# An expert stage's combine as two rounded products, with the gate weight moved to the middle rows

## The edit

The combine's left side becomes the plain 0/1 selection, and y is held as two rounded parts, `y_hi` (a rounding copy by ACT) and `y_lo` (the rest, a subtraction by VectorE), each of which gets a product of its own. The gate weight is applied earlier, when the middle rows are made: `slot_gates` finds the weight of every slot of a quad by eight small products, and `scalar_tensor_tensor` multiplies it in. ACT copies both column halves of y, and VectorE subtracts in both. Some buffers change place: midT moves into the ring's tensor, pickT into `terms_r`, `y_lo` into two pieces over other tensors.

```diff
@@ -158,8 +162,11 @@
         quads_i = sb("quads_i", [P, 5], i32)
         slot_no = sb("slot_no", [P, BLOCKS, SLOTS])
         pick = sb("pick", [P, TT, QUAD, SLOTS], f32r)
-        pick_w = sb("pick_w", [P, TT, QUAD, SLOTS])
-        pickT = sb("pickT", [P, TT, P])
+        slots_r = under("slots_r", [P, TT, QUAD + 1, SLOTS])
+        bias_rw = sb("bias_rw", [P, TT * (QUAD + 1) * SLOTS])[:, 0:KT * E]
+        pickT = terms_r[:, TERMS - 1, :].rearrange("p (t c) -> p t c", t=TT)
+        weight_q = sb("weight_q", [P, TT, QUAD + 1, 2], f32r)
+        gate_slots = sb("gate_slots", [P, QUAD])
 
 
         h_hi = terms_r[:, 0:16, :].rearrange("p (t b) (a n) -> p t (b a) n", t=TT, a=2)
...
@@ -170,12 +177,17 @@
             return h[:, t, g * 1024:(g + 1) * 1024].rearrange("p (n c) -> p c n", c=8)
 
         xgT = conv[:, :, :].rearrange("p k (i s) -> p k i s", i=QUAD)
-        rows_r = under("rows_r", [P, D])
-        y_all = sb("y", [P, D])
-        y = y_all[:, :]
-        bias_rw = pick_w[:, :, :, :].rearrange("p t i s -> p (t i s)")
+
+        y_hi = sb("y_hi", [P, D], f32r)
+        rows_r = y_hi
+
+        def y_lo(rows, cols):
+
+            part = y_lo_parts[cols.start // 1024]
+            return part[rows, cols.start % 1024:cols.start % 1024 + cols.stop - cols.start]
+
         act_sb, mid = u[:, 0, 0:256], u[:, 1, 0:256]
-        midT = par[:, 0:256].rearrange("p (c s) -> p c s", c=2)
+        midT = ring_xT[:, (RING + 2) * 2048:(RING + 2) * 2048 + 256].rearrange("p (c s) -> p c s", c=2)
 
         result = ring[:, 0:TT, :]
         wd_end = wd.rearrange("e (f p) n -> e p f n", p=P)
...
@@ -879,8 +894,10 @@
                     if n_is(n, 1):
                         act.wait_ge(rows_ps, 2)
                     half = slice(q % 2 * SLOTS, (q % 2 + 1) * SLOTS)
-                    nc.scalar.activation(y[half, 0:1024], ps_y[0:SLOTS, :, :].rearrange("p b n -> p (b n)"), ACT.Copy
-                                         ).then_inc(y_sb[0], 1)
+                    for g in range(2):
+                        nc.scalar.activation(y_hi[half, g * 1024:(g + 1) * 1024],
+                                             ps_y[g * SLOTS:(g + 1) * SLOTS, :, :].rearrange("p b n -> p (b n)"),
+                                             ACT.Copy).then_inc(y_hi_s, 1)
 
             act.wait_ge(cols_s, 64)
             copy_x(0)
...
@@ -900,16 +917,16 @@
             act.wait_ge(add_ps, 16 * last + 8)
             for c in range(4):
                 act.wait_ge(end_ps, c + 1)
-                nc.scalar.activation(y[SLOTS:P, c * 512:c * 512 + 256], ps_y[0:SLOTS, c % 2, 0:256], ACT.Copy
-                                     ).then_inc(end_y[0], 1)
+                for g in range(2):
+                    nc.scalar.activation(y_hi[SLOTS:P, c * 512 + g * 256:c * 512 + (g + 1) * 256],
+                                         ps_y[g * SLOTS:(g + 1) * SLOTS, c % 2, 0:256], ACT.Copy).then_inc(end_hi, 1)
                 if c == 1:
                     act.wait_ge(gain2_s, 16)
...
@@ -1215,6 +1233,9 @@
                 done(nc.vector.scalar_tensor_tensor(out=weight[:, t, :], in0=hot[:, 1, t, :],
                                                     scalar=gates[:, 1, t:t + 1], in1=weight[:, t, :],
                                                     op0=ALU.mult, op1=ALU.add))
+            done(nc.vector.tensor_copy(weight_r[:, :, :, 0], weight[:, :, :]))
+            done(nc.vector.tensor_tensor(weight_r[:, :, :, 1], weight[:, :, :], weight_r[:, :, :, 0].bitcast(f32),
+                                         ALU.subtract))
 
             def add_rows(adds, banks, skip_last=False):
 
...
@@ -1245,10 +1266,11 @@
                     adds = 16 * i - 8 if not ends else last_adds
                 dve.wait_ge(picked_s, i + 1)
                 wait(dve, pT_ps, 2 * i)
-                nc.vector.tensor_tensor(
-                    pick_w[:, :, :, :], pick[:, :, :, :].bitcast(f32),
-                    weight[:, :, ds(expert_of(QUAD * i), QUAD)].rearrange("p t (i o) -> p t i o", o=1)
-                    .broadcast_to([P, TT, QUAD, SLOTS]), ALU.mult).then_inc(weighted, 1)
+                nc.vector.tensor_copy(slots_r[:, :, 1:QUAD + 1, :], pick[:, :, :, :].bitcast(f32)).then_inc(weighted, 1)
+                quad_w = weight_r[:, :, ds(expert_of(QUAD * i), QUAD), :].bitcast(f32)
+                nc.vector.tensor_copy(slots_r[:, :, 0, :], pick[:, :, QUAD - 1, :].bitcast(f32)).then_inc(weight_q_s, 1)
+                nc.vector.tensor_copy(weight_q[:, :, 1:QUAD + 1, :], quad_w).then_inc(weight_q_s, 1)
+                nc.vector.tensor_copy(weight_q[:, :, 0, :], quad_w[:, :, QUAD - 1, :]).then_inc(weight_q_s, 1)
                 if not ends:
                     pick_slots(i + 1)
                 for q in range(QUAD):
...
@@ -1257,10 +1279,20 @@
                     combines = q % 2 == 0 and not (q == 0 and isinstance(i, int))
                     if ends and q == 2:
                         add_rows(16 * i, range(0, 2))
+                    if q == 0:
+                        dve.wait_ge(gates_ps, i + 1)
+                        lower, upper = slice(0, SLOTS), slice(SLOTS, P)
+                        for dst, src in ((gate_slots[lower, 0:QUAD - 1], ps_gates[lower, 1:QUAD, 0, :]),
+                                         (gate_slots[lower, QUAD - 1:QUAD], ps_gates[lower, 0:1, 0, :]),
+                                         (gate_slots[upper, :], ps_gates[upper, :, 1, :])):
+                            nc.vector.tensor_reduce(dst, src, AX.X, ALU.add).then_inc(gates_sb, 1)
+                        dve.wait_ge(gates_sb, 3 * i + 3)
                     dve.wait_ge(act_done, n + 1)
                     wait(dve, midT_ps, n)
                     up = 256 - q % 2 * 256
-                    nc.vector.tensor_tensor(mid, act_sb, ps_gu[:, up:up + 256], ALU.mult).then_inc(mid_done, 1)
+                    nc.vector.scalar_tensor_tensor(out=mid, in0=act_sb, scalar=gate_slots[:, q:q + 1],
+                                                   in1=ps_gu[:, up:up + 256], op0=ALU.mult, op1=ALU.mult
+                                                   ).then_inc(mid_done, 1)
                     if combines:
                         add_rows((adds, 16 * i)[q // 2], range(2 if ends and q == 2 else 0, 4),
                                  skip_last=ends and q == 2)
...
@@ -1278,12 +1310,15 @@
                                               ).then_inc(pT_sb, 1)
                     if q == QUAD - 1 and ends:
                         break
-                    chunk_used(dve, DOWN_END, n + 1)
                     wait(dve, add_ps, 8 * pair)
-                    if n_is(n, 1):
-                        dve.wait_ge(rows_ps, 2)
-                    nc.vector.tensor_copy(y[q % 2 * SLOTS:(q % 2 + 1) * SLOTS, 1024:2048],
-                                          ps_y[SLOTS:P, :, :].rearrange("p b n -> p (b n)")).then_inc(y_sb[1], 1)
+                    half = slice(q % 2 * SLOTS, (q % 2 + 1) * SLOTS)
+                    for g in range(2):
+                        cols = slice(g * 1024, (g + 1) * 1024)
+                        dve.wait_ge(y_hi_s, 2 * n + g + 1)
+                        ins = nc.vector.tensor_tensor(
+                            y_lo(half, cols), ps_y[g * SLOTS:(g + 1) * SLOTS, :, :].rearrange("p b n -> p (b n)"),
+                            y_hi[half, cols].bitcast(f32), ALU.subtract)
+                    ins.then_inc(y_lo_s, 1)
                     if n_is(n, 1):
                         scale_rows(1)
 
...
@@ -1306,9 +1341,13 @@
 
             def end_rows(c):
 
-                dve.wait_ge(end_ps, c + 1)
-                nc.vector.tensor_copy(y[SLOTS:P, c * 512 + 256:(c + 1) * 512], ps_y[SLOTS:P, c % 2, 0:256]
-                                      ).then_inc(end_y[1], 1)
+                half = slice(SLOTS, P)
+                for g in range(2):
+                    cols = slice(c * 512 + g * 256, c * 512 + (g + 1) * 256)
+                    dve.wait_ge(end_hi, 2 * c + g + 1)
+                    ins = nc.vector.tensor_tensor(y_lo(half, cols), ps_y[g * SLOTS:(g + 1) * SLOTS, c % 2, 0:256],
+                                                  y_hi[half, cols].bitcast(f32), ALU.subtract)
+                ins.then_inc(end_lo, 1)
 
             def end_add(c):
 
...
@@ -1580,6 +1619,19 @@
                                                   start=(at == 0), stop=(at == 3))
                     mm.then_inc(x_ps, 1)
 
+            def slot_gates(i, n):
+
+                pe.wait_ge(weighted, i + 1)
+                pe.wait_ge(weight_q_s, 3 * i + 3)
+                wait(pe, midT_sb, n)
+                for e in range(QUAD):
+                    for t in range(TT):
+                        mm = nc.tensor.matmul(ps_gates[:, e, :, :].rearrange("p a w -> p (a w)"),
+                                              slots_r[:, t, e:e + 2, :].rearrange("p i s -> p (i s)"),
+                                              weight_q[:, t, e:e + 2, :].rearrange("p i w -> p (i w)"),
```

(70 more changed lines are left out.)

## The computation

```python
def moe_ffn(h, router_w, router_b, w_gate, w_up, w_down):
    scores = jax.nn.sigmoid(h.astype(F32) @ router_w.astype(F32))
    ...  # two experts for each token, out of one group of eight
    gate = jnp.take_along_axis(scores, expert_idx, axis=1)
    gate = gate / gate.sum(-1, keepdims=True)
    ...
    def expert_block(args):
        xblk, e = args
        return (jax.nn.silu(xblk @ w_gate[e]) * (xblk @ w_up[e])) @ w_down[e]
    yb = lax.map(expert_block, (xb, block_expert)).reshape(n_blocks * MOE_BLOCK, D)
    return jnp.zeros((T, D), h.dtype).at[stok].add(yb[dest] * sgate[:, None].astype(h.dtype))

h = layer_norm(DEEPNORM_ALPHA * h + ffn, ln_ffn_g[i], ln_ffn_b[i])
```

## The kernel as it stood

| | |
|---|---|
| median of 3 runs | 1281.2 us (1279.52 to 1282.84) |
| the profiled execution, its span | 1279.2 us |
| PE / PEld / DVE / ACT busy | 1209.5 / 637.8 / 444.4 / 291.6 us |
| data moved | 462.86 MB |
| stream, 400 to 1050 us, in stretches of 50 or 100 us | 423 to 429 GB/s, DMA share 1.00 to 1.01 |
| stream, 350 to 400 us | 405 GB/s, DMA share 1.00 |
| one expert's gate and up products, 64 records (the chain, at 1150.80 us) | 13.73 us |
| one expert's down product, 32 records (the chain, at 1143.78 us) | 7.02 us |
| copy of half of y, by VectorE / by ACT, 64x1024 | 1.23 / 1.02 us |
| in the tail, a copy of 64x256 by VectorE / by ACT | 0.43 / 0.38 us |
| in the tail, one addition to h, 128x512 | 0.69 us |
| in the tail, statistics of two tiles | 1.28 us |

### One profiled run, no edit

The page is one execution under the profiler, slowest core; times in us unless marked ns, Lnnn a source line. Parts: engine busy times, 40 slices in busy tenths (PEclk is TensorE's granted clock), DMA queues, the critical chain, the costliest instruction groups (busy, mean ns, idle before and its releaser), DMA issues.

```text
span 1279.2 us, 15852 instructions
## 1 busy us (share of the span) xinstructions
PE 1209.5 (95%) x6203; PEld 637.8 (50%) x6203; DVE 444.4 (35%) x885; ACT 291.6 (23%) x424; POOL 287.1 (22%) x117
## 2 busy tenths in 40 slices
PE   9999999999899998999899898989998998999995
PEld 8999997787533432343243234323432432343332
DVE  3899999913423120212112121202121121102116
ACT  5655556433500300020020002000200110030001
POOL 6999998584320000000000000000000000000001
PEclk9999999999999999999999999999998999999998
DMA  9966755256999999999999999999999999999993
GB/s 291 223 181 187 198 167 214 85 194 263 407 396 430 427 427 428 428 428 428 429 429 428 429 428 428 411 430 427 427 430 429 426 427 431 428 414 423 429 413 155
DMA packets 107777, 462.86 MB, mean 362 GB/s; under 512 B 10704, under 2 KB 76240, under 8 KB 80080
## 3 DMA queue, kind: packets, MB, share of 16 engines
q1 hardware_dynamic: 107728, 462.19, 90.2%
HBM read 460.02 MB, written 2.10 MB: 361 GB/s over the span
## 4 chain that ended last, share of the span: by engine, by line
PE 68%; DMA 25%; DVE 2%; ACT 2%; issue 1%; POOL 1%; SPq 1%; DVEq 0%; ACTq 0%
PE ps L1706 27%; DMA ring<-in_wu 25%; PE ps L1399 14%; PE ps L1770 9%; PE ps L1509 6%; PE ps L1577 4%; PE ps L1606 3%; ACT conv L862 1%; PE ps L1386 1%; POOL ring_r L608 1%; PE ps L1642 1%; PE ps L1459 1%; PE ps L1701 1%; PE ps L1655 1%; DMA ring<-in_xT 1%
## 5 line engine op out<-in xcount | busy, mean ns | idle before, releaser
L1706 PE MATMUL ps<-ring,conv 128*64 128x512 f32 x2016 | 453.5, 605 | 34.9 <-DMA ring<-in_wu 30.2
L1706 PEld LDWEIGHTS ps<-ring,conv 128*64 128x64 f32 x2016 | 148.0, 139 | 332.8 <-issue 297.6
L1770 PE MATMUL ps<-ring,par 128*64 128x512 f32 x992 | 219.7, 595 | 4.6 <-DVE par L1269 4.6
L608 POOL TENSOR_TENSOR ring_r<-ring,ring_r 128x2048 fp32r<-128x2048 f32 x46 | 213.6, 4661 | 35.1 <-ACT ring_r L707 35.0
L647 POOL TENSOR_TENSOR rstd<-mv,minus_half 128x1 f32<-128x1 f32 (+1 forms) x3 | 2.9, 959 | 899.3 <-DVE mv L1338 886.7
L1263 DVE TENSOR_TENSOR u<-u,ps 128x256 f32<-128x256 f32 x32 | 13.5, 422 | 435.0 <-ACT u L872 435.0
L984 DVE SCALAR_TENSOR_TENSOR ps<-u,par,ps 128x256 f32<-128x256 f32 x400 | 158.2, 485 | 4.7 <-ACT ps L765 4.7
L1770 PEld LDWEIGHTS ps<-ring,par 128*64 128x64 f32 x992 | 68.5, 137 | 142.6 <-issue 135.3
L1399 PE MATMUL ps<-x_hi,ring_r 128*128 128x272 f32 x960 | 125.5, 288 | 0.0
L1399 PEld LDWEIGHTS ps<-x_hi,ring_r 128*128 128x128 f32 x960 | 122.0, 188 | 0.2
L1285 DVE COPY y<-ps 64x1024 f32<-64x1024 f32 x31 | 38.0, 1227 | 230.2 <-PE ps L1770 227.2
(11 more groups left out here) (211 smaller groups left out, 764.1 us busy)
## 6 DMA issues: line engine op xcount, KB each, us to landing
ring<-in_wd SPq DMA_DIRECT2D x62, 2048.0 KB, 15.7
ring<-in_wg SPq DMA_DIRECT2D x61, 2048.0 KB, 15.2
ring<-in_wu SPq DMA_DIRECT2D x60, 2048.0 KB, 19.5
ring<-in_w SPq DMA_DIRECT2D x46, 1024.0 KB, 6.0
ring<-in_wg SPq DMA_DIRECT2D x6, 1024.0 KB, 7.8
ring<-in_wu SPq DMA_DIRECT2D x6, 1024.0 KB, 9.9
ring<-in_wd SPq DMA_DIRECT2D x4, 1024.0 KB, 15.3
ring<-in_xT SPq DMA_DIRECT2D x4, 544.0 KB, 7.2
```

The source lines that it names most:

```text
L608: nc.gpsimd.tensor_tensor(ring_r[:, lo_slot(c), :], ring[:, raw_slot(c), :], ring_r[:, hi_slot(c), :].bitcast(f32), ALU.subtract).then_inc ...
L1706: mm = nc.tensor.matmul(ps_gu[hh * SLOTS:(hh + 1) * SLOTS, :].rearrange("p (a f) -> p a f", a=2), xgT[:, 4 * m + c, q, :], ring[:, pair_of ...
L1770: mm = nc.tensor.matmul(ps_y[g * SLOTS:(g + 1) * SLOTS, nb, :], midT[:, f % 2, (f // 2) * SLOTS:(f // 2 + 1) * SLOTS], ring[:, s, g * 1024 ...
```

## Measured

Run time stayed within half a per cent, up by 0.14%.

The change takes 1282.38 us (median of 20 runs, 1281.3 to 1285.39) against 1280.88 us before (20 runs, 1278.53 to 1284.16). The ratio is 1.0014, 95% interval 1.0008 to 1.0020. It is slower by 1.5 us between the medians (0.14 per cent by the ratio), where about 1 us less was forecast. The time lies inside the stated range, but it moved the other way.

A forecast was written before the change was run, and what follows sets the result against it. The weight stream was taken to bound the expert stage, hiding TensorE's saving; 0.2 to 1 us from the tail and perhaps 1 us from stream dips made 1281.2 less about 1, so 1280.2 us, range 1276.5 to 1284.

The forecast's parts named there:

- The stream limits, so TensorE's work does not move the end: Expert stage, from about 330 us to the end: weight stream is the limit, DMA share 1.01 at 429 GB/s.
- small dips of the stream: Dips in the weight stream's rate, which may give 1 us more of gain.
- The gate products give back some 10 us in all: Eight small gate products of each four experts give back some 10 us of TensorE's saving, estimated from weight loads.
- Each combine saves 0.44 us of TensorE, 49 us in all: A rounded pair costs 0.52 us against 0.96 each for float32: 0.44 us on each of 112 combines, about 49.
- a forecast of 35 to 40: TensorE's remaining saving, 35 to 40 us, becomes longer waits for weights, about 1.3 us per expert, not moving the end.
- The longer eviction of y hides: Expert stage: the longer eviction of y hides behind the next expert's products, 13.8 us.
- The tail gives 0.2 to 1 us, because VectorE becomes its limit: After the last weights: halved combines would save about 3 us, but VectorE's 3.5 us becomes the limit; 0.2 to 1 kept.
- Slower only if the clock falls before the last expert: Longer idling before weight groups lowers the clock through the last expert's products; with the longer tail, 1287 us; slower 0.12.

## Looking back

### Why the prediction was wrong

**The measured outcome and its main cause.** The change costs 1.5 us (ratio 1.0014, 1.0008 to 1.0020), because it puts eight small gate products, about 1 us of TensorE, into the middle of the first expert. There the weight stream does not yet run full, since the ring's chunks come free only as that expert's products are made. In the traces the stream fell from 374 to 327 GB/s between 350 and 360 us, and stayed at 378 and 383 with the gate products left out or moved. With only these eight products moved to a wait for ACT, in the first quad alone, the kernel took 1281.37 us against 1281.17 before (0.9998, 0.9989 to 1.0006). With nothing of the change but 1.1 us of spare products at that place, the kernel before took 1282.77 against 1281.35 us (1.0018, 1.0009 to 1.0027). Made six times over, the first quad's products cost 9.4 us against before.

**"The stream limits, so TensorE's work does not move the end": right in the steady part, wrong at its start.** This is the step that failed. The prediction read the stream's rate from 400 us on, let it stand for the whole stage from 330 us, and priced all that the change adds to TensorE as work hidden behind it. It took "small dips of the stream" as something that might give 1 us more of gain. In the kernel before two of them stand behind the routing (374 GB/s from 350 to 360 us, 378 from 370 to 380), and they were the sign of the opposite: in the first expert the next load waits for a product, and 1.1 us added to the products there cost 1.4 us in the median. From the issue of the second expert's first down weights to the last up weights it takes 878.5 to 880.8 us, in seven profiles whose issues lie between 360.0 and 369.8 us, so a late issue is not made good. The steady rate, 429 GB/s from 950 to 1050 us in both kernels, is close to a ceiling: the Trainium skill, Perfetto Trace Analysis, in the section Roofline, puts what one core's 16 DMA engines can do together at about 435 GB/s. The traces stay below it over long stretches and leave the stream little room to catch up.

**"The gate products give back some 10 us in all": right in size, wrong in place.** The 64 records are busy for 8.4 us. With the first quad's group moved behind a wait and the other seven left in place, the kernel took 1281.37 us against 1281.17, so the seven cost nothing that can be measured, and the price lay in the one group of the first expert. (Larger groups are not free there: with the seven made three times over, 16 us more of TensorE, it took 1287.42 us.) The estimate was booked against a saving in the same sum, though the two never meet: nothing is combined before the third expert.

**"Each combine saves 0.44 us of TensorE, 49 us in all": over-sized.** TensorE is busy 29 us less (1209.5 to 1180.3), net of the gate products, against a forecast of 35 to 40. Four of a combine's eight parts now take 2.8 us, not the forecast's 2.1, where they took 3.8. The timeline of the kernel after (VectorE, then TensorE) shows who sets the pace:

```profile
820.62 1.27 DVE L1247 TENSOR_TENSOR h<-h,ps 128x512 f32<-128x512 f32 x2
822.12 1.29 DVE L1247 TENSOR_TENSOR h<-h,ps 128x512 f32<-128x512 f32 x2 [0.23 <-PE ps L1654]
```

```profile
819.83 0.50 PE L1653 MATMUL ps<-y_hi,terms_r 128*128 128x512 f32 x1
...
821.36 0.50 PE L1653 MATMUL ps<-y_hi,terms_r 128*128 128x512 f32 x1 [0.20 <-DVE h L1247]
```

The parts go through two banks in turn, and each needs one addition of 0.65 us before its bank is free: four additions are 2.6 us, and the products wait for them. This did not touch the time, since the rest of the saving became waiting for weights, 46.3 us in place of 30.2.

**"The longer eviction of y hides": right.** With the gate weights left out and the two-part y kept, the kernel took 1280.5 us against 1281.17 (0.9997, 0.9989 to 1.0006).

**"The tail gives 0.2 to 1 us, because VectorE becomes its limit": right.** From the last up weights to the end it was 38.6 us and is 38.0, and the chain there now goes through VectorE's subtractions, additions and statistics.

**"Slower only if the clock falls before the last expert": the wrong way to be slower.** The last expert's products take 7.11 us for 32 records, as before, though TensorE waits 16 us more in all. The clock did fall, but elsewhere: in the first gathering, behind a wait of 1.48 us, in both profiles of the change and in two of its four variants (without gate weights, and with the other quads' products tripled), for about 1.0 to 1.3 us; and in both kernels where one loop goes over into the next, near 800 us. The Trainium skill, TensorE: Matmul & The Clock Gate, says in What's actually happening that the number of products at the lower clock differs from run to run of one kernel. It speaks of a kernel's start. The two profiles of the change differ in the same way at this place: in one the gathering is slow from its first pair of products on, in the other from its third.

**What stays open.** The traces' terms are +0.9 us for the gate products and -0.6 us for the tail, 0.3 us together; 1.5 and 1.9 us were measured. The remainder of 1 us or so would fit the fall of the clock in the first gathering, with which the stream's other dip goes (413 to 361 GB/s from 340 to 350 us, and 356 with the gate products left out). That it happens more often with the change, and why it should, is not shown: there are two profiles of the change and one of every other kernel, and the kernel without gate weights had the fall, its issue 1.3 us late for that, and lost nothing in the median (interval -1.4 to +0.8 us).

### What to carry to other kernels

A stage whose average says "the stream limits" can have places where it does not: its first loads, before the first buffers come free, and the places where the engines go from one loop to the next. Look at the rate in slices of 10 us, and where it is below its plateau treat the engine that frees the buffers as the critical one; new work goes behind a wait there, since a saving in a later part of the stage did not pay it back. And before a product is made cheaper, look at what stands beside it in the same two-bank rotation: it may set the pace next.

### What the runs showed of the hardware

Small products are not free. Eight float32-rounded products of 4 columns with weights of 128x128 take 0.95 to 1.05 us, about 0.12 us each. Forty-eight of them in a row took 8.3 us in the one profile of it, and the granted clock was 0.72 from 340 to 350 us, around them, although TensorE counts as busy for all of them.

TensorE stands still for 2.4 to 3.0 us where it enters the second loop, in all eight profiles. In seven of them the clock fell for the products behind it: 64 records that otherwise take 13.8 us took 15.55 us in the kernel before. In the eighth they took 13.95 us after a halt of 2.55 us, so such a halt does not always bring the clock down.
